# One prompt tile in place of two multiplied by w_out inside the last sequence

**Profile.** The page is one execution under the profiler, slowest core; times in us unless marked ns, Lnnn a source line. Parts: engine busy times, 40 slices in busy tenths (PEclk is TensorE's granted clock), DMA queues, the critical chain, the costliest instruction groups (busy, mean ns, idle before and its releaser), DMA issues.

```text
span 1455.4 us, 29419 instructions
## 1 busy us (share of the span) xinstructions
PE 1363.1 (94%) x11340; PEld 926.3 (64%) x11340; DVE 911.6 (63%) x1581; ACT 675.9 (46%) x1507; POOL 611.0 (42%) x562
## 2 busy tenths in 40 slices
PE   7999997887999879999898999999999999999996
PEld 4555453544444436665445888888888888888885
DVE  5787886785778735666566566666666665233334
ACT  6333315655667635664556444444444444321122
POOL 3234334785667642402324234444334440360524
PEclk9999997988999999999999999999999999999998
DMA  9457555100000066774343032233332227995743
GB/s 355 156 190 259 183 195 207 37 1 1 1 1 2 1 263 244 288 298 112 101 130 102 25 89 81 73 88 88 88 88 64 61 76 190 306 264 181 227 143 123
DMA packets 150472, 195.82 MB, mean 135 GB/s; under 512 B 5307, under 2 KB 130207, under 8 KB 147735
## 3 DMA queue, kind: packets, MB, share of 16 engines
q1 hardware_dynamic: 138799, 127.36, 28.7%
q0 software_dynamic: 11520, 67.11, 12.6%
q10 hardware_dynamic: 56, 0.01, 0.0%
HBM read 168.12 MB, written 30.75 MB: 137 GB/s over the span
## 4 chain that ended last, share of the span: by engine, by line
PE 38%; DVE 10%; issue 5%; ACT 5%; DMA 3%; POOL 1%; DVEq 1%; SPq 0%; ACTq 0%; POOLq 0%
PE psum L2075 25%; PE psum L1395 4%; DVE arena L2493 2%; PE psum L1251 2%; DMA arena<-in_w_gate 2%; PE psum L1263 2%; DVE arena L2541 2%; ACT arena L2259 1%; PE psum L1289 1%; ACT arena L2316 1%; DVE arena L2572 1%; PE psum L1311 1%; DMA arena<-in_cache_kv_sel,sel_idx 1%; DVE arena L2547 1%; ACT arena L2300 1%
## 5 line engine op out<-in xcount | busy, mean ns | idle before, releaser
L2075 PE MATMUL psum<-arena 128*128 128x272 f16 x5544 | 645.9, 278 | 8.5 <-ACT arena L2300 5.5
L2075 PEld LDWEIGHTS psum<-arena 128*128 128x128 f16 x5544 | 536.4, 97 | 116.7 <-ACT arena L2300 6.8
L2493 DVE SCALAR_TENSOR_TENSOR arena<-arena 128x512 f16<-128x512 f32 x154 | 133.8, 900 | 127.2 <-ACT arena L2259 127.2
L3007 PE MATMUL psum<-arena 128*128 128x512 f16 (+1 forms) x768 | 150.9, 354 | 0.0
L2763 POOL DMA_INDIRECT arena<-in_cache_kv_cmp,cmp_idx x64 | 81.5, 1274 | 128.9 <-PE psum L3032 93.6
L1132 POOL TENSOR_TENSOR arena<-arena 128x768 f32<-128x768 f32 (+3 forms) x96 | 131.3, 1382 | 5.0
L1001 ACT ACTIVATE arena<-psum,arena 128x384 f32<-128x384 f32 (+3 forms) x192 | 104.5, 552 | 56.3 <-DVE arena L1045 25.5
L3007 PEld LDWEIGHTS psum<-arena 128*128 128x128 f16 x768 | 74.0, 97 | 71.8 <-issue 2.9
L945 PE MATMUL psum<-arena 128*128 128x128 f32 x528 | 89.2, 293 | 9.3 <-POOL arena L1132 9.2
L1395 PE MATMUL psum<-arena 128*128 128x512 f16 (+1 forms) x432 | 97.2, 382 | 0.0
L2629 DVE SCALAR_TENSOR_TENSOR arena<-arena 128x1408 f16<-128x1408 f32 x28 | 53.7, 1922 | 64.8 <-ACT arena L2399 64.8
(11 more groups left out here) (310 smaller groups left out, 1919.4 us busy)
## 6 DMA issues: line engine op xcount, KB each, us to landing
arena<-in_w_down SPq DMA_DIRECT2D x40, 704.0 KB, 8.6
ops_dram<-arena SPq DMA_DIRECT2D x44, 272.0 KB, 2.6
arena<-ops_dram SPq DMA_DIRECT2D x4, 2992.0 KB, 10.9
arena<-in_w_gate SPq DMA_DIRECT2D x22, 512.0 KB, 5.1
arena<-in_w_up SPq DMA_DIRECT2D x22, 512.0 KB, 6.8
arena<-in_x_prompt SPq DMA_DIRECT2D x16, 512.0 KB, 5.1
arena<-in_w_in SPq DMA_DIRECT2D x8, 908.0 KB, 11.9
arena<-in_cache_kv_win SPq DMA_DIRECT2D x8, 512.0 KB, 3.3
```

The lines of the kernel that those rows point to most:

```text
L2075: ins = pe.matmul(out[:, 0:TC], w[wp][:, k, :], x[xp][:, k, c * TC:(c + 1) * TC], start=(first and k == 0 and i == 0), stop=(k == n_k - 1 ...
L2493: nc.vector.scalar_tensor_tensor(slots[w][name][1], raw_q[name], WS, slots[w][name][0], ALU.mult, ALU.subtract).then_inc(w_low, 1)
L3007: ins = pe.matmul(dst[:, 0:n], hT[s][xp][:, k, :], w_in[wp][:, k, c0:c0 + n], start=(k == 0 and i == 0), stop=(k == KD - 1 and i == 2))
```

**Starting point.**

| | before |
|---|---|
| median of 3 runs | 1459.02 us (1457.2 to 1462.27) |
| profiled execution's own time | 1457.19 us |
| its span | 1455.4 us |
| TensorE busy | 1363.1 us (94%) |
| VectorE busy | 911.6 us (63%) |
| ScalarE busy | 675.9 us (46%) |
| GpSimd busy | 611.0 us (42%) |
| matmuls with w_out (L1395) | 432, 97.2 us |
| share of the chain that ended last: TensorE | 38% |
| the same: TensorE, L1395 | 4% |

**Computes.**

```python
def merge(o_cmp, o_sel, o_win, gates, pool_y, w_out):
    g = jax.nn.sigmoid(gates.astype(jnp.float32))
    o = g[..., 0:1] * o_cmp + g[..., 1:2] * o_sel + g[..., 2:3] * o_win
    B, T = pool_y.shape[:2]
    mixed = jnp.concatenate([o.reshape(B, T, ATT_W).astype(pool_y.dtype), pool_y], axis=-1)
    return mixed @ w_out

# prompt (the sample tokens go the same way)
xp = xp + rms_norm(merge(oc, osl, ow, gates, py, w_out[l]), g_post_mix[l])
xp = ffn_block(xp, g_pre_ffn[l], g_post_ffn[l], w_gate[l], w_up[l], w_down[l])
```

**Change tried.** In the last sequence each of the eight blocks multiplies tile 0 alone (6 matmuls in place of 12). The product of tile 1 is computed whole by `project(1)`, the first thing behind the sequence, and only from p = 2 on does `project` wait for the sample tile's halves.

```diff
             b = SB - 1
             pe.wait_ge(mix_ready, 2)
-            pair_block(pe, 0)
-            pair_block(pe, 1)
+            tile_block(pe, 0)
+            tile_block(pe, 1)
             turn_p(b, 0)
             turn_p(b, 1)
-            pair_block(pe, 2)
+            tile_block(pe, 2)
             turn_out(b - 1)
             values(b, 0)
             turn_p(b, 2)
...
-            pair_block(pe, 6)
+            tile_block(pe, 6)
             turn_out(b)
-            pair_block(pe, 7)
-
-        def pair_block(pe, k):
+            tile_block(pe, 7)
+
+        def tile_block(pe, k):
 
             if k < POOL_LOWS:
                 pe.wait_ge(out_pooled, k + 1)
             else:
                 pe.wait_ge(out_split, k - POOL_LOWS + 1)
-            for p in (1, 0) if k < KD - 1 else (0, 1):
+            for p in (0,):
                 if k == 0:
-                    pe.wait_ge(*((chunk_saved, 5 * SB), (kT_ready, 9 * SB))[p])
+                    pe.wait_ge(chunk_saved, 5 * SB)
+                    pe.wait_ge(kT_ready, 9 * SB)
                 ins = out_block(pe, p, k, P)
                 if k == KD - 1:
                     ins.then_inc(o_done, 1)
...
             def project(p):
-                pe.wait_ge(mix_ready, NT + 1)
+                if p > 1:
+                    pe.wait_ge(mix_ready, NT + 1)
                 if p >= 5:
                     pe.wait_ge(x1_done, p - 1)
...
+            project(1)
             project(2)
             for p in range(3, TILES):
                 project(p)
```

More of the change, by code:

```diff
@@ L1365, in sample_pe @@
             turn_p(b, 2)
-            pair_block(pe, 3)
+            tile_block(pe, 3)
             values(b, 1)
             turn_p(b, 3)
-            pair_block(pe, 4)
+            tile_block(pe, 4)
             values(b, 2)
             turn_p(b, 4)
-            pair_block(pe, 5)
+            tile_block(pe, 5)
             values(b, 3)
             values(b, 4)
-            pair_block(pe, 6)
+            tile_block(pe, 6)
             turn_out(b)
-            pair_block(pe, 7)
-        def pair_block(pe, k):
+            tile_block(pe, 7)
+        def tile_block(pe, k):
             if k < POOL_LOWS:
```

**Effect.** The kernel needs nearly the same time, 0.28% more.

| | before | after |
|---|---|---|
| median | 1459.44 us (11 runs, 1457.2 to 1462.98) | 1464.97 us (11 runs, 1460.18 to 1468.76) |
| ratio, after over before on the same chips | | 1.0028, 95% interval 1.0015 to 1.0040 |
| span of the profiled execution | 1455.4 us | 1461.6 us |

What follows compares the result with a forecast made beforehand. TensorE was taken to set the pace in this stretch and the feed-forward part behind it. Lost cover of +2.6 us less 0.4 us of returned wait gave +2.2 us: 1461.2 us, range 1458.0 to 1465.0.

Steps and rivals of the forecast that it cites:

- the wait of 0.45 us: Behind blocks 0 and 1, transposes wait for ScalarE's last-sequence exponential; one-tile blocks lose 2.6 us of cover.
- the other six shortened blocks bring no new wait: In the rest of the last sequence the shorter blocks still outlast the copies, so no new wait there.
- the wait for GpSimd's split of the sample tile: Ahead of the sample tile's product: a 0.42 us wait, now covered by the moved matmuls, brings back 0.4 us.
- the strongest way to a slower result: The new 3 us gap lowers TensorE's clock, costing 1.7 us or twice that; slower was given 0.16.
- a gap that it read as 4.1 us: TensorE gap in 710 to 720 us before the change, followed by a granted clock of 0.83 over ten us.
- the sum: Lost cover +2.6 us less returned wait 0.4 us: +2.2 us when TensorE reaches the first two tiles' turns.
- the slow case: Clock falls behind the new gap where work is densest, costing twice 1.7 us, for 1464.5 us; slower 0.16.
- the last sequence's own values end some 8 us earlier: In the last sequence, with shorter blocks, its own values end some 8 us earlier.
- nothing behind the turn of tile 0 changes: The first tile's earlier normalization buys nothing, since its turn stays in the middle of the fourth tile's product.

Runs made afterwards that it cites:

- the kernels with 114 and with 126: 114: the change, but blocks 0 and 1 multiply both tiles again, ratio 1.0001 to before; 126: the whole change, ratio 1.0028 to before.

**Why the prediction was half right.**

The main cause of the measured outcome: 12 matmuls of the second tile were taken out of a place where TensorE waits for the last sequence's softmax anyway and put where every matmul is paid. That is 2.6 us. With the first two of the eight blocks (blocks 0 and 1) multiplying both tiles again, and all else as in the change, the kernel is back at before (ratio 1.0001), and the way from the end of the last sequence's scores to the turn of the normalized tile 0 takes 46.52 us as before, against 50.39 to 50.73 us in three profiles of the change. The rest, 1.3 to 1.6 us, is a lower TensorE clock behind the gap, the idle time that the missing matmuls leave.

- Forecast: the wait of 0.45 us grows by 2.6 us, the other six shortened blocks bring no new wait. Right in what it costs. The first softmax turn of the last sequence started 7.86 to 7.87 us behind the last scores in seven of eight profiles (8.23 us with the gap filled by useless matmuls), with 24 matmuls or with 12 ahead of it, so VectorE and ScalarE end this wait and not TensorE. The wait became 2.69 us behind a stall of 0.24 us; the kernel in which only blocks 0 and 1 were shortened lost 2.58 us on that way at full clock, and with only blocks 2 to 7 shortened it lost 0.00 us.
- Forecast: 0.4 us come back because the moved matmuls cover the wait for GpSimd's split of the sample tile. Wrong. The row it rested on is of the weight loads, which run ahead of the matmuls: it showed them idle for 0.42 us before the first load of 64 columns. After the change GpSimd has long finished (its last subtraction runs from 688.73 to 689.82 us), and the same 0.42 us stand there, now put down to nothing:

```profile
699.27 5.76 PEld L1396 LDWEIGHTS psum<-arena 128*64 128x64 f16 x28 [0.42 <-issue]
```

  The matmuls themselves did not stand still for it. The 84 that end at the turn of tile 0 took 18.41 us before, the 126 of the change 27.50 us: 42 more in 9.09 us, 0.216 us each. At the price between the kernels with 114 and with 126 (24.90 and 27.50 us, 2.60 us for 12) 42 cost 9.1 us; had a wait of 0.42 us been covered, they would have added only 8.7 us. So nothing came back.
- Forecast: the sum has no term for a fall of the clock; the fall was named as the strongest way to a slower result, with 1.7 us or twice that. Leaving it out of the sum is the step that failed. The clock fell behind the gap in all three profiles of the change and in one of two of a kernel that has the same gap but no other shortened block, and in none of three profiles without the gap (before, the first two blocks with both tiles again, and the gap filled); it cost 1.27 us (50.39 against 46.52 + 2.60), 1.55 and 1.61 us in the change. So the price of 1.7 us was about right and its double was not seen here. What the forecast leaned on was a gap that it read as 4.1 us from a window that ends at 720 us; the whole gap was 4.96 us:

```profile
720.83 0.98 PE L2063 MATMUL psum<-arena 64*128 64x64 f32 x8 [4.96 <-ACT arena L2223]
```

  That the clock also falls behind 2.7 to 2.8 us (and once behind 1.85 us, with a stall of 1.07 us shortly ahead) was not in the rows that the forecast was made from. With useless matmuls in the gap, and the same work moved, the clock stayed at 1.00 and the way was 1.2 us shorter. That points to the idle time and not to the moved work, but it is one profile, and the clock held in one profile with the gap too.
- Forecast: the sum is +2.2 us, 1461.2 us. Measured +4.1 us by the ratio, and +3.9 to 4.2 us on the way: 2.6 + 1.3 to 1.6 - 0.0. The median of 1464.97 us lies 0.03 us inside the range of 1458.0 to 1465.0 us, and the effect of 0.28% just within 0.3% (its interval reaches 0.40%); both are luck. The term for the clock was sized at zero where it measured 1.3 to 1.6 us, and the returned 0.4 us were not there. That the median is near the 1464.5 us named for the slow case is luck too: that time is only reached with the clock's price taken twice (1459.0 + 2.2 + 3.4 = 1464.6 us), and the traces show it once.
- Forecast: the last sequence's own values end some 8 us earlier. The turn behind its last folding came 27.85 us behind the last scores before and 22.63 us with the change, 5.2 us earlier, and 6.5 us earlier with only blocks 2 to 7 shortened. The sum did not use this.
- Forecast: nothing behind the turn of tile 0 changes, since tiles 0 and 1 are turned in the middle of tile 3's product however early they are normalized. Right: from that turn to the end it took 746.6 us in both first profiles, and 745.6 to 746.1 us in the six other profiles.

The six shortened blocks are neutral: with them alone shortened TensorE shows no idle time between the first softmax turn and the turn of tile 0, so the last sequence's copies fit behind even one tile's block, and what is taken out there comes back behind the sequence, before the next thing that anyone waits for. The chain does not see the order inside a stretch in which TensorE is never idle; it sees only what is taken out of a stretch with idle time.

By the Trainium skill, page "TensorE: Matmul & The Clock Gate", section "What's actually happening", the array runs at one of two clocks, 1.2 or 2.4 GHz, and idling puts it on the lower one. The traces agree: a block of six took 1.39 us at a granted clock of 1.00, and 2.69 us in the third profile of the change, from 679.49 to 682.18 us, where the clock granted in 679 to 682 us was 0.50.

What stays open: why the clock held in one of five executions with the gap. And the timed runs do not tell 2.6 from 4.1 us by themselves (intervals of the ratio to before: 1.0010 to 1.0035 with blocks 0 and 1 shortened, 0.9996 to 1.0025 with the gap filled, 1.0015 to 1.0040 and 1.0015 to 1.0044 for the change); the split into moved work and clock rests on the traces.

**What to carry to other kernels.**

Before independent work is moved out of a tail, look at what each piece covers: the pieces that fit ahead of a wait that another engine ends are free, the pieces in a stretch without idle time are worth their own length wherever they stand. Count a new gap of TensorE twice, as the idle time and as the slower matmuls that can follow it (here, behind 2.8 to 2.9 us of idle time, 1.2 to 1.6 us more in four of five profiles). And read a wait of the weight loads together with the matmuls' row: only if the matmuls stand still as well is there something to gain.

**What the runs showed of the hardware.**

The softmax chain that ends the wait is itself long, and the traces put most of that beside GpSimd. VectorE's instructions on 64 x 1 and 64 x 2 numbers can take 0.15 us (L1537 below), but three of them took 1 to 2 us, each until GpSimd's instruction on w_out had ended. The first is L1534, 1.96 us in the chain of waits, from 666.17 to 668.13 us. The other two in VectorE's timeline after:

```profile
668.15 0.98 DVE L1536 COPY arena<-arena 64x2 f32<-64x2 f32 x1
669.17 0.15 DVE L1537 TENSOR_TENSOR arena<-arena 64x2 f32<-64x2 f32 x1
669.36 1.86 DVE L1538 TENSOR_SCALAR arena<-arena 64x2 f32<-64x2 f32 x1
```

and GpSimd:

```profile
666.11 2.00 POOL L1219 TENSOR_TENSOR arena<-arena 128x1024 f16<-128x1024 f32 x1
668.07 1.05 POOL L1215 TENSOR_SCALAR arena<-arena 128x1024 f32<-128x1024 f32 x1
669.20 2.00 POOL L1219 TENSOR_TENSOR arena<-arena 128x1024 f16<-128x1024 f32 x1
```

The ends are 666.17 + 1.96 = 668.13 us beside 666.11 + 2.00 = 668.11 us; 668.15 + 0.98 = 669.13 us beside 668.07 + 1.05 = 669.12 us; 669.36 + 1.86 = 671.22 us beside 669.20 + 2.00 = 671.20 us. The Trainium skill, page "SBUF — State Buffer", section "SBUF: two separate sides", describes such an exclusive lock on a port pair that the two engines share; the trace agrees with it in these ends. The chain of before has the same three instructions at 1.96, 0.99 and 1.87 us. No run here moved the GpSimd work away, so that the wait would shrink with it is argued and not shown.

The second is the spread. Eight profiles of kernels that are the same up to the last sequence reached the end of that sequence's scores (L1294) between 662.25 and 670.19 us, 8 us apart, with granted clocks between 0.78 and 1.00 in 520 to 540 us. A difference of two profiled spans is therefore no measure of a change of 4 us here; the time between two points on both sides of the change was: it came out at 46.52 us both before and with only blocks 2 to 7 shortened, though their spans differ by 0.8 us.
